# Splitting the conditioning sums of a trunk kernel between VectorE and TensorE, with the first transfers reordered

## The chip, the cores and the metric

The kernel runs on one core of a Trainium2 chip. TensorE multiplies matrices, VectorE, ScalarE and GpSimd work elementwise, and SyncE, ScalarE and GpSimd issue transfers (DMA). The metric is the time of one execution in microseconds; lower is better. Times before: 563.4 us, median of three runs (563.24 to 563.43).

## The reference

One layer of a trunk on 512 rows of 1024 channels, all float32. Cut to what the change touches:

```python
c_act = silu(c)                                     # c has 1024 numbers
mod = c_act @ w_ada + b_ada                         # w_ada is 1024 x 6144
sh1, sc1, g1, sh2, sc2, g2 = split(mod, 6)          # 1024 each
h = rmsnorm(x, norm1_g) * (1 + sc1) + sh1
proj = h @ w_in                                     # 1024 x 2048: columns [B | C | h | v]
# then: gated convolution and causal pooling -> y_mix; x = x + g1 * (y_mix @ w_out)
# then: a second modulated norm, a grouped top-2 mixture of 16 experts, a final norm
```

The first modulated norm needs `sh1` and `sc1`, which is the product of `c_act` with the first 2048 columns of `w_ada`, 8 MB of weights; each element of them is used once.

## The kernel before, in words

The kernel is written as one program for each engine, with semaphores between them; the order within an engine is the order of the code. Tiles have 128 partitions. `ring` has six slots of 2 MB, through which all large weights go.

The part that the change touches is the start, up to the first tile of the input projection:

- SyncE issues in one queue: four small parameter transfers (`prm`), the four row tiles of x (512 KB each), eight transfers of 1 MB of `w_ada` (two of its eight 128-row chunks each, first for `sh1`, `j = 0`, then for `sc1`, `j = 1`), then eight transfers of 1 MB of `w_in` in the order v, C, h, B (two halves each). ScalarE issues `pool_w`, the router's weights and bias and `norm2_g` ahead of its first computation.
- ScalarE forms `c_act` (silu), then for each tile of x the sum of squares (L504), then after VectorE's mean a square root (L507), and after VectorE's reciprocal root the scaled rows (L511), in the buffer `yT`.
- TensorE transposes these into eight banks (L1210); ScalarE copies the eight banks to `yT` (L515) once all are done.
- VectorE, from the reciprocal root on, forms the conditioning sums: sixteen times `acc = weights * c_act[k] + acc` over 128x1024 (L741), eight for `j = 0` and eight for `j = 1`. That leaves a partial sum for each of the 128 partitions; TensorE adds the partitions with eight 128x1 matmuls against ones for each `j` (L1219). VectorE then forms `mod1`, shift and scale by channel (L757, L758).
- Each channel chunk k is modulated by VectorE (L768), split in a high part by ScalarE (L529) and a low part by VectorE (L764), and the first projection tile takes three matmuls for each k: high by high, low by high, high by low (L1248). The weights are split in the same manner: ScalarE L523, GpSimd L419.

From there on 16 projection tiles, 8 tiles of the output projection, the second norm, routing and the experts follow; the later sums (`j = 2` to 5) are dealt out between them on VectorE, and wait on counters (`ada_ok`) that the change renumbers.

Of the kernel before, what the change touches and what calls it, by code (L numbers as in the profile page):

```python
# [14 lines left out]
P = 128  # L15
# [4 lines left out]
def hybrid_block(nc, x, c, w_in, conv_w, pool_w, pool_scale, w_out, norm1_g, norm2_g,  # L20
# [21 lines left out]
    with ctx:  # L42
# [3 lines left out]
        def sem(name):  # L46
# [62 lines left out]
        final_bc = yflat[:, 3 * D:4 * D]  # L109
        xg = [scale2_bc[:, :], shift2_bc[:, :]]  # L110
# [28 lines left out]
        ada1_in = [sem(f"ada1_in{i}") for i in range(8)]  # L139
# [5 lines left out]
        brow_in = [sem(f"brow_in{i}") for i in range(6)]  # L145
# [3 lines left out]
        sq_ok, ms_ok, root_ok, rstd_ok, xn_ok, xT_pe, xT_ok = (  # L149
            sem(n) for n in ("sq_ok", "ms_ok", "root_ok", "rstd_ok", "xn_ok", "xT_pe", "xT_ok"))  # L150
        mod1_ok, half_done, act_ev, dve_ev = (
            sem(n) for n in ("mod1_ok", "half_done", "act_ev", "dve_ev"))
        pooled_ok, pool_pe, pool_ev, bc_pe, bc_ev, scale_ok = (
            sem(n) for n in ("pooled_ok", "pool_pe", "pool_ev", "bc_pe", "bc_ev", "scale_ok"))
        x2_ok, sq2_ok, ms2_ok, root2_ok, rstd2_ok, h2_ok = (
            sem(n) for n in ("x2_ok", "sq2_ok", "ms2_ok", "root2_ok", "rstd2_ok", "h2_ok"))
# [10 lines left out]
        icnt_ok, filled = sem("icnt_ok"), sem("filled")  # L167
# [10 lines left out]
        last_stored, low_rows, all_rows, fin_rstd, fin_stat, fin_sq, fin_root, res_ok, out_in = (  # L178
            sem(n) for n in ("last_stored", "low_rows", "all_rows", "fin_rstd", "fin_stat", "fin_sq", "fin_root", "res_ok", "out_in"))
# [22 lines left out]
        ADA_FROM, ADA_PER = 5, 3  # L202
        BEFORE_MIX = 24
# [3 lines left out]
        MIX_ORDER = list(range(NC, KD)) + list(range(NC))  # L207

# [53 lines left out]
        def _(sp):  # L262
            def ada(j, half, to, signals, ks):
                src = w_ada[0, half * 4 * P:(half * 4 + 4) * P, j * D:(j + 1) * D].rearrange("(k p) n -> p k n", p=P)
                for q in range(0, 4, ks):
# [3 lines left out]
            rows = 2 * KD  # L269
            sp.dma_start(prm[0:KD, :], c.rearrange("b (k p) -> (b k) p", p=P)).then_inc(prm_in, 16)  # L270
            sp.dma_start(prm[KD:rows, :], norm1_g.rearrange("b (k p) -> (b k) p", p=P)).then_inc(prm_in, 16)
            sp.dma_start(prm[rows:rows + TAPS * NC, :],
                         conv_w.rearrange("l k (i p) -> (l k i) p", p=P)).then_inc(prm_in, 16)
            sp.dma_start(prm[rows + TAPS * NC:32, :], pool_scale.rearrange("l (i p) -> (l i) p", p=P)).then_inc(prm_in, 16)
# [5 lines left out]
            ada(1, 1, 3, ada1_in[6:8], 2)  # L280
            for n, m in enumerate(WORDER):
                if m == "h":
                    sp.wait_ge(ada_ok, 4)
                if m == "B":
                    sp.wait_ge(ada_ok, 8)
                g = GROUP[m]
                for half in range(2):
                    sp.dma_start(ring_w[WSLOT[m]][:, 4 * half:4 * half + 4, :],
                                 w_in[0, half * 4 * P:(half + 1) * 4 * P, g * CW:(g + 1) * CW]
                                 .rearrange("(k p) n -> p k n", p=P)).then_inc(win_in[n][half], 16)  # L290
            for j in range(2, 5):
                for half in range(2):
                    n = 2 * (j - 2) + half
                    if n == 2:
                        sp.wait_ge(lhs_low, 2 * NG)
                    else:
                        sp.wait_ge(ada_ok, {0: 12, 1: 16}.get(n, 4 * (n + 2)))
                    ada(j, half, ADA_SLOTS[j][half], [ada2_in[n]], 4)
            for half in range(2):
                sp.wait_ge(ada_ok, (32, 36)[half])  # L300
# [10 lines left out]
            sp.wait_ge(ada_ok, 40)  # L311
# [5 lines left out]
            sp.wait_ge(ada_ok, 44)  # L317
# [4 lines left out]
            sp.wait_ge(ada_ok, 48)  # L322
# [56 lines left out]
        def _(pool):  # L379
# [7 lines left out]
            for j in range(2):  # L387
                pool.wait_ge(acc_zero, j + 1)
                pool.dma_start(acc[0:1, j, :], b_ada[:, j * D:(j + 1) * D]).then_inc(brow_in[j], 16)
# [101 lines left out]
        def _(act):  # L491

            rows = 2 * KD
            act.dma_start(pool_w_sb, pool_w[0].rearrange("g c d -> c g d")).then_inc(poolw_in, 16)
            act.dma_start(wr[:, :, :], w_router.rearrange("(k p) e -> p k e", p=P)).then_inc(router_in, 16)
            act.dma_start(bias_bc[:, :], router_bias.rearrange("(a e) -> a e", a=1).to_broadcast([P, E])).then_inc(router_in, 16)
            act.dma_start(scale2_bc[:, :], norm2_g.to_broadcast([P, D])).then_inc(norm2_in, 16)

            act.wait_ge(prmT_ok, 1)
            nc.scalar.activation(c_act[:], prmT[:, 0:KD], ACT.Silu).then_inc(cact_ok, 1)  # L500

            for t in range(NT):
                act.wait_ge(x_in[t], 16)
                nc.scalar.activation(yflat[:, t * D:(t + 1) * D], x_sb[:, t, :], ACT.Square,  # L504
# [5 lines left out]
            for t in range(NT):  # L510
                nc.scalar.activation(yflat[:, t * D:(t + 1) * D], x_sb[:, t, :], ACT.Copy,  # L511
                                     scale=stat[:, 2, t:t + 1]).then_inc(xn_ok, 1)
# [12 lines left out]
            for b in range(2):  # L525
                split_half(b)
            for k in range(KD):
                act.wait_ge(hT_full, k + 1)
                nc.scalar.activation(hT[0][:, k, :], yT[:, k, :], ACT.Copy).then_inc(rhs_high, 1)  # L529

# [172 lines left out]
        def _(dve):  # L703
# [13 lines left out]
            def inverse_root(cols, signal):  # L717
# [6 lines left out]
                V.tensor_tensor(r, r, w, ALU.mult).then_inc(signal, 1)  # L724
# [5 lines left out]
            def ada(j, k):  # L730

                n = 8 * j + k
                if j < 2:
                    dve.wait_ge(ada1_in[n // 2], 16)
                else:
                    dve.wait_ge(ada2_in[(n - 16) // 4], 16)
                if k == 0:
# [10 lines left out]
            V.reciprocal(icnt[:], icnt[:]).then_inc(icnt_ok, 1)  # L748
# [3 lines left out]
            for j in range(2):  # L752
                for k in range(KD):
                    ada(j, k)
# [3 lines left out]
            V.scalar_tensor_tensor(out=mod1[:, 1, :], in0=bank[7][:, KD:2 * KD], scalar=1.0, in1=prmT[:, KD:2 * KD],  # L758
# [3 lines left out]
            def norm_low(k):  # L762
                dve.wait_ge(rhs_high, k + 1)
                V.tensor_tensor(hT[1][:, k, :], yT[:, k, :], as_f32(hT[0][:, k, :]), ALU.subtract).then_inc(rhs_low, 1)  # L764

            for k in range(KD):
# [3 lines left out]
                if k:  # L770
                    norm_low(k - 1)
            norm_low(KD - 1)

            todo = [(j, k) for j in range(2, 6) for k in range(KD)]
            dve.wait_ge(icnt_ok, 1)
# [80 lines left out]
            def norm2_root(n, lo, hi):  # L856
# [3 lines left out]
                inverse_root(slice(lo, hi), rstd2_ok)  # L860
                dve.wait_ge(rstd2_ok, n)
# [315 lines left out]
            def final_rows(pair):  # L1177
                dve.wait_ge(fin_stat, pair + 1)
                dve.wait_ge(fin_root, pair + 1)
                inverse_root(slice(2 * pair, 2 * pair + 2), fin_rstd)  # L1180
                dve.wait_ge(fin_rstd, pair + 1)
# [18 lines left out]
        def _(pe):  # L1200
# [7 lines left out]
            for k in range(KD):  # L1208
                for t in range(NT):
                    last = nc.tensor.transpose(bank[k][:, t * P:(t + 1) * P],  # L1210
                                               yflat[:, t * D + k * P:t * D + (k + 1) * P], ident[:])
                last.then_inc(xT_pe, 1)

            pe.wait_ge(const_ok, 2)
            pe.wait_ge(xT_ok, KD)
            for j in range(2):
                pe.wait_ge(ada_ok, 8 * (j + 1))
                for k in range(KD):
# [247 lines left out]
```

## Time and profile before

| | |
|---|---|
| median of three runs | 563.4 us |
| the profiled execution: its own time / its span | 563.07 / 561.4 us |
| mean granted TensorE clock over the span | 0.936 |
| TensorE busy | 468.3 us (83%) |
| VectorE busy | 469.2 us (84%) |
| ScalarE busy | 311.3 us (55%) |
| GpSimd busy | 126.0 us (22%) |
| HBM traffic | 298 GB/s over the span |

In the views, PE is TensorE's matmuls and PEld its weight loads, DVE is VectorE, ACT ScalarE, POOL GpSimd, and SPq, ACTq and POOLq are the sequencers that issue transfers. A granted clock of 1.0 is 2.4 GHz and 0.5 is 1.2 GHz. Up to the first change of level that the trace holds, the clock column shows 1.00 whatever the engine had, so there the durations tell the level. A float32 matmul stands in the trace as two records.

### The profile page before, as it was taken

To read this page: it belongs to the slowest core of one execution; us is meant where nothing else is said; L and a number is where in the kernel's file an instruction comes from. 1 tells how busy PE (TensorE), PEld (TensorE's weight loads), DVE (VectorE), ACT (ScalarE), POOL (GpSimd) and SP (SyncE) were. 2 spreads that over 40 slices of the span, in tenths; PEclk is the share of its full clock that TensorE was granted. 3 is DMA by queue.
4 is the path that set the end of the run, shared out by engine and by line. 5 is a ranking of instruction groups with operands and counts; after the bars stand their busy time and mean duration, and the time that the engine had idled before them with its cause. 6 is when DMAs were issued, how large, how long until landed. Compare 5 with 4: busy or idle time off the path is not lost.

```text
span 561.4 us, 6390 instructions
## 1 busy us (share of the span) xinstructions
PE 468.3 (83%) x2251; PEld 379.4 (68%) x2251; DVE 469.2 (84%) x485; ACT 311.3 (55%) x405; POOL 126.0 (22%) x121
## 2 busy tenths in 40 slices
PE   0337999999899984589999999999999999999600
PEld 0336778777677862477788888888888888888400
DVE  0696488999678697959999999999999999998756
ACT  2533332232424355257777788787877878776102
POOL 3022444666345410300200102010020100000240
PEclk9966999999999998599999999999999999999855
DMA  7999641756954724376999999999999999935384
GB/s 264 411 394 388 252 150 55 260 220 219 359 237 153 297 113 187 113 268 226 377 352 407 395 414 410 411 413 412 412 410 413 412 412 411 411 145 182 104 301 158
DMA packets 47510, 167.40 MB, mean 298 GB/s; under 512 B 3552, under 2 KB 4096, under 8 KB 47488
## 3 DMA queue, kind: packets, MB, share of 16 engines
q1 hardware_dynamic: 39104, 143.15, 66.2%
q0 software_dynamic: 6384, 22.57, 10.6%
q10 hardware_dynamic: 2000, 1.38, 0.9%
q8 instruction: 13, 0.21, 0.1%
q14 instruction: 9, 0.07, 0.0%
HBM read 154.52 MB, written 12.58 MB: 298 GB/s over the span
## 4 chain that ended last, share of the span: by engine, by line
PE 68%; DVE 17%; issue 4%; DMA 4%; ACT 3%; POOL 3%; SPq 0%; POOLq 0%; DVEq 0%; ACTq 0%
PE bank L1334 44%; PE bank L1248 12%; PE bank L1290 4%; DVE acc L741 4%; PE bank L1324 3%; POOL low L419 2%; DVE ring_low L833 2%; DMA x_sb<-in_x_dram 2%; DVE low L839 1%; PE bank L1273 1%; DVE yT L985 1%; DMA ring<-y_rows,slot_main 1%; PE bank L1357 1%; PE bank L1235 1%; DVE ring L1185 1%
## 5 line engine op out<-in xcount | busy, mean ns | idle before, releaser
L1334 PE MATMUL bank<-ring_low,high 128*128 128x512 f32 x384 | 120.6, 394 | 0.0
L833 DVE TENSOR_TENSOR ring_low<-ring,low 128x2048 fp32r<-128x2048 f32 x48 | 108.2, 2282 | 1.2 <-ACT low L601 1.2
L833 DVE TENSOR_TENSOR ring_low<-ring,high 128x2048 fp32r<-128x2048 f32 x48 | 108.2, 2281 | 0.0
L601 ACT ACTIVATE high<-ring 128x1024 fp32r<-128x1024 f32 x96 | 97.1, 1055 | 10.1 <-PE bank L1334 9.0
L601 ACT ACTIVATE low<-ring 128x1024 fp32r<-128x1024 f32 x96 | 96.9, 1055 | 6.1 <-PE bank L1334 5.1
L1334 PEld LDWEIGHTS bank<-ring_low,high 128*128 128x128 f32 x384 | 73.2, 191 | 15.7
L741 DVE SCALAR_TENSOR_TENSOR acc<-ring,c_act,acc 128x1024 f32<-128x1024 f32 x48 | 74.1, 1544 | 4.0
L1334 PE MATMUL bank<-high 128*128 128x512 f32 x192 | 62.2, 406 | 6.0 <-issue 3.3
L1334 PE MATMUL bank<-low,high 128*128 128x512 f32 x192 | 62.0, 401 | 3.8 <-DVE low L1085 3.1
L1334 PE MATMUL bank<-low 128*128 128x512 f32 x192 | 60.4, 392 | 0.0
L419 POOL TENSOR_TENSOR low<-ring,high 128x512 fp32r<-128x512 f32 x32 | 49.1, 1535 | 49.4 <-ACT high L523 49.4
L1334 PE MATMUL bank<-high,low 128*128 128x512 f32 x192 | 60.1, 395 | 0.0
L1248 PE MATMUL bank<-high 128*128 128x512 f32 x128 | 54.5, 425 | 4.2 <-DVE low L764 2.8
L523 ACT ACTIVATE high<-ring 128x512 fp32r<-128x512 f32 x32 | 20.2, 631 | 66.7 <-PE bank L1248 60.2
L1248 PE MATMUL bank<-low,high 128*128 128x512 f32 x128 | 50.8, 397 | 0.0
L1248 PE MATMUL bank<-high,low 128*128 128x512 f32 x128 | 50.7, 396 | 0.0
L1334 PEld LDWEIGHTS bank<-high 128*128 128x128 f32 x192 | 35.8, 194 | 13.4 <-issue 4.7
L1334 PEld LDWEIGHTS bank<-low,high 128*128 128x128 f32 x192 | 35.3, 190 | 10.9 <-DVE acc L1049 3.3
L1334 PEld LDWEIGHTS bank<-high,low 128*128 128x128 f32 x192 | 36.6, 191 | 7.9
L1334 PEld LDWEIGHTS bank<-low 128*128 128x128 f32 x192 | 36.5, 190 | 7.8
L439 POOL DMA_DIRECT2D y_rows<-acc x15 | 8.6, 574 | 136.6 <-DVE acc L1049 136.6
L1248 PEld LDWEIGHTS bank<-high 128*128 128x128 f32 x128 | 24.6, 192 | 13.2 <-issue 6.0
(170 smaller groups left out, 654.7 us busy)
## 6 DMA issues: line engine op xcount, KB each, us to landing
ring<-in_w_gate_up_dram SPq DMA_DIRECT2D x32, 2048.0 KB, 11.5
ring<-in_w_down_dram SPq DMA_DIRECT2D x16, 2048.0 KB, 12.0
ring<-in_w_ada_dram SPq DMA_DIRECT2D x8, 2048.0 KB, 10.8
ring<-in_w_ada_dram SPq DMA_DIRECT2D x8, 1024.0 KB, 17.9
ring<-in_w_in_dram SPq DMA_DIRECT2D x8, 1024.0 KB, 15.4
y_rows<-acc POOLq DMA_DIRECT2D x15, 512.0 KB, 7.0
ring<-in_w_out_dram SPq DMA_DIRECT2D x2, 2048.0 KB, 7.8
x_sb<-in_x_dram SPq DMA_DIRECT2D x4, 512.0 KB, 10.0
```

Source lines behind the costliest of these rows:

```text
L419: nc.gpsimd.tensor_tensor(wsplit[1][:, b % 2], lhs_half(b), as_f32(wsplit[0][:, b % 2]), ALU.subtract).then_inc(lhs_low, 1)
L439: pool.dma_start(y_dram[e * P:(e + 1) * P, :], y_sb[e % 2]).then_inc(stored[e % 2], 16)
L523: nc.scalar.activation(wsplit[0][:, b % 2], lhs_half(b), ACT.Copy).then_inc(lhs_high, 1)
L601: nc.scalar.activation(to, ring_k[slot_of(kind, e, odd, k // 4)][:, k % 4, :], ACT.Copy).then_inc(piece_high, 1)
L741: V.scalar_tensor_tensor(out=acc[:, j % 2, :], in0=ring_k[ADA_SLOTS[j][k // 4]][:, k % 4, :], scalar=c_act[:, k:k + 1], in1=acc[:, j % 2, ...
L833: V.tensor_tensor(two(low_k[slot][:, k:k + 2, :]), two(ring_k[slot][:, k:k + 2, :]), as_f32(pair_high[at]), ALU.subtract).then_inc(pair_lo ...
L839: V.tensor_tensor(hT[1][:, i, :], wout_half(h, i), as_f32(hT[0][:, i, :]), ALU.subtract).then_inc(rhs_low, 1)
L985: ins = V.tensor_tensor(onehot[:, :, e:e + 2, :], q.unsqueeze(3).to_broadcast([P, NT, 2, P]), iota_1[:].unsqueeze(1).unsqueeze(1).to_broad ...
L1248: last = mm(bank[n % 4][:], wsplit[w][:, b % 2, k % 4, :], hT[h][:, k, :], start=k == 0 and q == 0, stop=k == KD - 1 and q == 2)
L1290: last = mm(bank[n % 4][:], wsplit[r][:, b % 2, i % 4, :], hT[w][:, i, :], start=i == 0 and q == 0, stop=i == KD - 1 and q == 2)
L1324: last = nc.tensor.transpose(bank[5 + k // 4][:, (k % 4) * P:(k % 4 + 1) * P], xg[i][:, k * P:(k + 1) * P], ident[:])
L1334: last = mm(bank[to + h][:], left[a][:, k, :], w[:, h * HALF:(h + 1) * HALF], start=k == 0 and q == 0, stop=k == (KD if kind == GU else KF ...
```

## The change

- **Transfers.** The four `prm` transfers move from SyncE's queue to the head of ScalarE's; x is first in SyncE's. The four transfers that ScalarE issued move to SyncE, behind the projection's weights: `pool_w` ahead of h, the router's after B, `norm2_g` between the first two later blocks of `w_ada`. The first half of v is issued ahead of the last four chunks of `sc1`, which now come in four transfers of 512 KB.
- **ScalarE.** A first square root on a dummy (`root_warm`) stands ahead of the sums of squares. The scaled rows go to four buffers other than `yT`, and each bank is copied as soon as it is transposed.
- **The sums.** VectorE adds twelve chunks (eight of `j = 0`, four of `j = 1`). The last four chunks of `j = 1` are multiplied by TensorE directly, eight 128x1 matmuls for each chunk, with the weights as the stationary operand; the eight matmuls that add VectorE's partitions for `j = 1` accumulate in the same bank behind them.
- **The modulation.** Three of eight chunks (3, 5, 7) are modulated by ScalarE, and the second half of v is split between them.
- Some semaphores of VectorE for its own order are replaced by its ordering counter.

```diff
             for t in range(NT):
                 sp.dma_start(x_sb[:, t, :], x[0, t * P:(t + 1) * P, :]).then_inc(x_in[t], 16)
             ada(0, 0, 0, ada1_in[0:2], 2)
             ada(0, 1, 1, ada1_in[2:4], 2)
             ada(1, 0, 2, ada1_in[4:6], 2)
-            ada(1, 1, 3, ada1_in[6:8], 2)
             for n, m in enumerate(WORDER):
                 if m == "h":
+                    sp.wait_ge(xT_pe, KD)
+                    sp.dma_start(pool_w_sb, pool_w[0].rearrange("g c d -> c g d")).then_inc(poolw_in, 16)
                     sp.wait_ge(ada_ok, 4)
...
                 for half in range(2):
+                    if n == 0 and half == 1:
+                        ada(1, 1, 3, ada1_in[6:10], 1)
                     sp.dma_start(ring_w[WSLOT[m]][:, 4 * half:4 * half + 4, :],
...
             act.wait_ge(prmT_ok, 1)
             nc.scalar.activation(c_act[:], prmT[:, 0:KD], ACT.Silu).then_inc(cact_ok, 1)
+            act.wait_ge(const_ok, 2)
+            nc.scalar.activation(root_warm[:], ones[:, 0:1], ACT.Sqrt)
...
-            act.wait_ge(xT_pe, KD)
             for k in range(KD):
-                nc.scalar.activation(yT[:, k, :], bank[k][:], ACT.Copy).then_inc(xT_ok, 1)
+                act.wait_ge(xT_pe, k + 1)
+                nc.scalar.activation(yT[:, k, :], bank[k % (KD - 1)][:], ACT.Copy).then_inc(xT_ok, 1)
...
-            for j in range(2):
-                for k in range(KD):
-                    ada(j, k)
+            for n in range(ADA_PE_FROM):      # KD + 4 = 12
+                ada(n // KD, n % KD)
             dve.wait_ge(acc_used, 2)
...
+            def modulate(k):                  # ScalarE, for k in 3, 5, 7
+                act.wait_ge(mod1_ok, 2)
+                act.wait_ge(xT_ok, k + 1)
+                nc.scalar.activation(yT[:, k, :], yT[:, k, :], ACT.Identity, scale=mod1[:, 1, k:k + 1],
+                                     bias=mod1[:, 0, k:k + 1]).then_inc(hT_act, 1)
...
-            pe.wait_ge(xT_ok, KD)
-            for j in range(2):
-                pe.wait_ge(ada_ok, 8 * (j + 1))
-                for k in range(KD):
-                    last = mm(bank[7][:, j * KD + k:j * KD + k + 1], acc[:, j, k * P:(k + 1) * P], ones[:, 0:1],
-                              start=True, stop=True)
-                last.then_inc(acc_used, 1)
+            def row_sums(j, b):
+                pe.wait_ge(ada_ok, (KD, ADA_PE_FROM)[j])
+                for k in range(KD):
+                    last = mm(bank[b][:, k:k + 1], acc[:, j, k * P:(k + 1) * P], ones[:, 0:1],
+                              start=j == 0, stop=j == 0 or k == KD - 1)
+                last.then_inc(acc_used, 1)
+
+            def direct_sums(r):
+                pe.wait_ge(ada1_in[6 + r - 4], 16)
+                for k in range(KD):
+                    last = mm(bank[6][:, k:k + 1], ring_k[3][:, r - 4, k * P:(k + 1) * P], c_act[:, r:r + 1],
+                              start=k == 0 and r == 4, stop=False)
+                return last
+
+            row_sums(0, 7)
+            pe.wait_ge(xT_ok, KD - 1)
+            for r in range(4, KD):
+                last = direct_sums(r)
+            last.then_inc(ada_pe, 1)
+            row_sums(1, 6)
+            pe.wait_ge(xT_ok, KD)
```

TensorE between the transposes and the first projection tile, before (one program row is one matmul; L1219 adds the partitions, L1248 is the first tile):

```order
L1210 MATMUL bank<-ident,yT 128x128 x31
L1219 MATMUL bank<-ones,acc 128x1 [waits ada_ok,xT_ok,const_ok]
L1219 MATMUL bank<-ones,acc 128x1 x7
L1219 MATMUL bank<-ones,acc 128x1 [waits ada_ok]
L1219 MATMUL bank<-ones,acc 128x1 x7
L1248 MATMUL bank<-high 128x512 [waits rhs_low,lhs_low]
```

The same place after (L1269 adds the partitions, L1277 multiplies weight chunks as they land):

```order
L1258 MATMUL bank<-ident,shift_bc 128x128
L1269 MATMUL bank<-ones,acc 128x1 [waits ada_ok,cact_ok,const_ok]
L1269 MATMUL bank<-ones,acc 128x1 x7
L1277 MATMUL bank<-c_act,ring 128x1 [waits ada1_in6,xT_ok]
L1277 MATMUL bank<-c_act,ring 128x1 x7
L1277 MATMUL bank<-c_act,ring 128x1 [waits ada1_in7]
L1277 MATMUL bank<-c_act,ring 128x1 x7
L1277 MATMUL bank<-c_act,ring 128x1 [waits ada1_in8]
L1277 MATMUL bank<-c_act,ring 128x1 x7
L1277 MATMUL bank<-c_act,ring 128x1 [waits ada1_in9]
L1277 MATMUL bank<-c_act,ring 128x1 x7
L1269 MATMUL bank<-ones,acc 128x1 [waits ada_ok]
```

Thirty-two matmuls have come between the two sets of eight, each group of eight behind the landing of its chunk, and the second set stands behind all of them.

SyncE's queue at its start, before (`in_x` is x, `in_w_ada` the conditioning weights, `in_w_in` the projection's):

```order
L274 DMA prm<-in_pool_scale_dram 4x128
L276 DMA x_sb<-in_x_dram 128x1024 x4
L266 DMA ring<-in_w_ada_dram 128x2x1024 x8
L288 DMA ring<-in_w_in_dram 128x4x512 x4
L288 DMA ring<-in_w_in_dram 128x4x512 [waits ada_ok]
```

and after:

```order
L280 DMA x_sb<-in_x_dram 128x1024 x4
L276 DMA ring<-in_w_ada_dram 128x2x1024 x6
L295 DMA ring<-in_w_in_dram 128x4x512
L276 DMA ring<-in_w_ada_dram 128x1024 x4
L295 DMA ring<-in_w_in_dram 128x4x512 x3
L287 DMA work<-in_pool_w_dram 128x4x128 [waits xT_pe]
L295 DMA ring<-in_w_in_dram 128x4x512 [waits ada_ok]
```

The order of bytes up to the second half of v is the same but for that one exchange; ahead of x nothing is left.

## Rows read from the trace of the kernel before

**Rows 1.** Chain of waits, start to first tiles (start us, length us, what)

```profile
3.85 11.18 DMA x_sb<-in_x_dram
15.06 1.15 ACT yT L504 x2
16.23 0.32 ACT L507
16.55 0.97 issue
...
18.73 1.30 DVE acc L741
...
39.59 2.11 DVE acc L741
41.74 3.59 PE bank L1219 x16
...
45.62 0.99 DVE yT L768
46.64 0.64 ACT high L529
47.30 0.69 DVE low L764
...
55.02 1.28 POOL low L419
```

**Rows 2.** Stretches: length, busy us of each engine, clock, DMA share, GB/s

```profile
0.00:3.00 3.00, 0.00 (x0) 0.00 (x0) 0.00 (x0) 0.00 (x0) 2.23 (x8) 1.00 0.21 62
3.00:6.00 3.00, 0.28 (x1) 0.18 (x1) 0.19 (x1) 1.49 (x2) 2.92 (x15) 1.00 0.81 193
6.00:9.00 3.00, 0.00 (x0) 0.00 (x0) 0.00 (x0) 0.00 (x0) 0.02 (x1) 1.00 0.91 284
9.00:12.00 3.00, 0.00 (x0) 0.00 (x0) 0.00 (x0) 1.15 (x2) 0.00 (x0) 1.00 1.02 407
33.00:37.50 4.50, 3.55 (x16) 3.49 (x16) 4.19 (x4) 0.75 (x2) 0.04 (x1) 0.50 1.05 387
41.00:45.50 4.50, 3.58 (x16) 3.49 (x16) 0.83 (x3) 0.59 (x1) 1.39 (x2) 0.50 1.05 386
45.62:56.15 10.53, 8.01 (x24) 5.99 (x24) 9.17 (x16) 5.46 (x9) 2.37 (x3) 0.66 1.05 390
56.15:145.00 88.85, 87.03 (x358) 66.54 (x358) 71.21 (x63) 26.71 (x45) 47.84 (x34) 1.00 0.55 200
```

**Rows 3.** Timeline of the start: issues, x, and both halves of v

```profile
0.94 0.43 ACTq L494 DMA_DIRECT2D work<-in_pool_w_dram  x1
2.51 2.90 SPq L276 DMA_DIRECT2D x_sb<-in_x_dram  x4
38.25 0.63 ACT L523 ACTIVATE high<-ring 128x512 fp32r<-128x512 f32 x1 [4.49 <-DMA ring<-in_w_in_dram]
40.96 0.63 ACT L523 ACTIVATE high<-ring 128x512 fp32r<-128x512 f32 x1 [2.08 <-DMA ring<-in_w_in_dram]
```

**Rows 4.** DMA issues of the page: how many, KB each, us to landing

```profile
scale_bc<-in_norm_g_dram ACTq DMA_DIRECT2D x1, 512.0 KB, 9.6
work<-in_pool_w_dram ACTq DMA_DIRECT2D x1, 256.0 KB, 3.2
wr<-in_w_router_dram ACTq DMA_DIRECT2D x1, 64.0 KB, 3.0
```

**Rows 5.** By line, TensorE: duration ns min/median/max, first and last start

```profile
L1219 PEld LDWEIGHTS bank<-ones,acc x32: 288/333/338, 33.8 to 44.9; 128*128 128x128 f32 x32
L1210 PEld LDWEIGHTS bank<-ident,yT x32: 141/230/230, 23.2 to 29.3; 128*128 128x128 f32 x32
```

**Rows 6.** Timeline of TensorE's first tiles

```profile
48.14 0.77 PE L1248 MATMUL bank<-high 128*128 128x512 f32 x1 [2.83 <-DVE low L764]
50.84 0.63 PE L1248 MATMUL bank<-high 128*128 128x512 f32 x1
51.26 0.63 PE L1248 MATMUL bank<-low,high 128*128 128x512 f32 x1
57.15 0.40 PE L1248 MATMUL bank<-high 128*128 128x512 f32 x1
57.38 0.39 PE L1248 MATMUL bank<-low,high 128*128 128x512 f32 x1
```

More of the change, by code:

```diff
@@ L138, in hybrid_block @@
             sem(n) for n in ("prm_in", "router_in", "poolw_in", "norm2_in", "final_in"))
-        ada1_in = [sem(f"ada1_in{i}") for i in range(8)]
+        ada1_in = [sem(f"ada1_in{i}") for i in range(10)]
         x_in = [sem(f"x_in{t}") for t in range(NT)]
@@ L144, in hybrid_block @@
         slot_in = [sem(f"slot_in{i}") for i in range(6)]
-        brow_in = [sem(f"brow_in{i}") for i in range(6)]
+        brow01_in = sem("brow01_in")
+        brow_in = [None, None] + [sem(f"brow_in{i}") for i in range(2, 6)]
         const_ok, acc_zero, pads_ok, pool_order = (sem(n) for n in ("const_ok", "acc_zero", "pads_ok", "pool_order"))
@@ L207, in hybrid_block, with channel_full @@
         MIX_ORDER = list(range(NC, KD)) + list(range(NC))
+        def channel_full(k):
+            if k in MOD_ACT:
+                return hT_act, MOD_ACT.index(k) + 1
+            return hT_full, k + 1 - sum(a < k for a in MOD_ACT)
         def lhs_half(b):
@@ L523, in split_half, with norm_high @@
                 nc.scalar.activation(wsplit[0][:, b % 2], lhs_half(b), ACT.Copy).then_inc(lhs_high, 1)
-            for b in range(2):
-                split_half(b)
-            for k in range(KD):
-                act.wait_ge(hT_full, k + 1)
-                nc.scalar.activation(hT[0][:, k, :], yT[:, k, :], ACT.Copy).then_inc(rhs_high, 1)
+            def modulate(k):
[3 more added lines that the diff above has]
+                                     bias=mod1[:, 0, k:k + 1]).then_inc(hT_act, 1)
+            def norm_high(k):
+                act.wait_ge(*channel_full(k))
+                nc.scalar.activation(hT[0][:, k, :], yT[:, k, :], ACT.Copy).then_inc(rhs_high, 1)
+            split_half(0)
+            norm_high(0)
+            norm_high(1)
+            modulate(3)
+            norm_high(2)
+            norm_high(3)
+            modulate(5)
+            split_half(1)
+            norm_high(4)
+            norm_high(5)
+            modulate(7)
+            norm_high(6)
+            norm_high(7)
             def evacuate(n):
@@ L762, in norm_low, with modulate @@
             def norm_low(k):
+                dve.wait_ge(*channel_full(k))
                 dve.wait_ge(rhs_high, k + 1)
                 V.tensor_tensor(hT[1][:, k, :], yT[:, k, :], as_f32(hT[0][:, k, :]), ALU.subtract).then_inc(rhs_low, 1)
-            for k in range(KD):
+            def modulate(k):
                 dve.wait_ge(xT_ok, k + 1)
@@ L769, in _ @@
                                 ALU.mult, ALU.add).then_inc(hT_full, 1)
-                if k:
-                    norm_low(k - 1)
-            norm_low(KD - 1)
+            modulate(0)
+            modulate(1)
+            norm_low(0)
+            modulate(2)
+            norm_low(1)
+            norm_low(2)
+            modulate(4)
+            norm_low(3)
+            modulate(6)
+            for k in range(4, KD):
+                norm_low(k)
             todo = [(j, k) for j in range(2, 6) for k in range(KD)]
-            dve.wait_ge(icnt_ok, 1)
             def after(n):
```

95 lines of the change are left out of this document (53 added, 42 removed).

## The prediction

> **What bounds the kernel now.** I read the chain of waits first, at its start [rows 1]. It is one file: x lands, the last sum of squares ends, ScalarE loads a table and takes the root (16.23 to 17.5), VectorE works through sixteen conditioning sums from 18.73 to 41.70, TensorE adds partitions until 45.33, VectorE starts to modulate at 45.62, and the first projection matmul comes at 48.14 [rows 6]. Then the stretches [rows 2]: from 56.15 to 145 TensorE is busy 87.03 of 88.85 us, so what the start gains or loses by the end of the first tile (56.15) reaches the end one to one; everything later hangs on that work's progress, and its weights are prefetched by the same progress. Third, the landings: the halves of v land at 38.25 and 40.96 [rows 3], so the last `w_ada` chunk, which is ahead of v in the queue, had landed by about 38.25 - 2.71 = 35.5 us, while VectorE took it up at 39.59. VectorE, not the transfers, sets the pace of the sums: sixteen at 1.39 us from start to start ((39.59 - 18.73) / 15).
>
> **Part 1: the transfers come earlier.** Two things go from in front of x. Its issue moves from 2.51 to about 0.94 us, where the queue now starts [rows 3]: 1.57 us. And 512 + 256 + 64 KB that ScalarE issued at once go behind the weights [rows 4]; 0.85 MB at the 407 GB/s of 9 to 12 us is 2.1 us. Until 9 us the engines were at 0.81 and 0.91 busy for only 193 and 284 GB/s [rows 2], so the small pieces cost a little more than their bytes. I take 4.0 us for all later landings; bounds 1.6 (the issue alone) and 5.0. The second half of v then lands at 37.0. A half is 1 MB and takes 40.96 - 38.25 = 2.71 us, a 512 KB chunk half of that. The four last chunks of `sc1`, counted back from the 37.0 - 2.7 = 34.3 of the last, land at 30.2, 31.6, 32.9 and 34.3 (the first between 29.2 and 32.6).
>
> The Trainium skill, DMA: Bandwidth & Descriptors, section "Issuing engines are not separate DMA queues", says that transfers issued by any engine run on the same 16 DMA engines and interleave. By that rule moving ScalarE's transfers behind is worth their bytes, and `prm` on another queue costs x nothing more; the trace's low rate until 9 us agrees.
>
> **Part 2: VectorE and ScalarE.** x lands 3 to 4 us earlier, and the table load in front of the real root (1.29 us from its start to the root) goes to a place where ScalarE waits. VectorE would start its sums near 14 to 15 instead of 18.73 and end twelve of them near 15 + 12 x 1.39 = 31.7. TensorE's transposes start by as much earlier, their copies run beside them, and the first set of partition sums (its `j = 0` ready near 26) is done before 30. All this is cover: what it saves is worth nothing if TensorE's queue is late behind it, which is the next step.
>
> **Part 3: the direct sums.** TensorE gets 4 x 8 new matmuls, then the eight of the second set. The trace has this form, a float32 128x128 weight load with one moving column: sixteen records for eight matmuls in 3.55 and 3.58 us, both sets at a granted clock of 0.5 [rows 2], a weight load of 333 ns each [rows 5]. The form is bound by its weight load, and one chunk costs 3.55 us whoever holds the weights. VectorE did it in 1.39. So at this price TensorE is not fed by the landings (1.35 us apart) but falls behind them: start at 30.2, four chunks 4 x 3.55 = 14.2 to 44.4, second set 3.6 to 48.0, and 0.29 to the first modulation as before: 48.3 against 45.62, 2.7 us later. VectorE has been done since about 32 and waits.
>
> The clock decides this price, and no row shows the form at full clock. The other end: the same 128x512 matmuls start 0.42 us apart at 0.5 (50.84, 51.26) and 0.23 us at 1.0 (57.15, 57.38) [rows 6], a ratio of 0.54, which makes a chunk 1.9 us. I take 3.55, since all 32 records of this form ran there, and those of the second set did not bring the clock up. TensorE will also have stood idle from some 28 to 30.2, and in the trace the clock was down at 33 after TensorE had been idle from 29.7.
>
> **Part 4: the first tile.** Before it took 10.53 us from the first modulation, with VectorE busy 9.17 [rows 2]. VectorE's work falls from 8 x (0.46 + 0.60) (steps as in the chain) by three modulations to about 8.2 us with its first ones; ScalarE has three more, beside a wait. But at half clock TensorE is the bound: first matmul 2.5 us after the modulation, eleven at 0.42 until the clock rises (here 4.7 us after the first, 48.14 to about 52.9), then thirteen at 0.23: 2.5 + 4.7 + 3.0 = 10.2, or 0.3 saved. The wait for GpSimd's split behind the tile (0.2 us before, the split started at 55.02) should go, as ScalarE is free a little earlier. Saved: 0.5. If the modulation were slower on ScalarE (its copies of 128x512 take 0.6 us each, nine of which plus three modulations are 7.3 us) the tile would still not see it.
>
> **Sum.** +2.7 - 0.5 = +2.2 us on the profiled execution's 563.07 (span 561.4 and 1.7 around it), 565.3; the median of the runs is 0.33 above that execution, so I forecast 565.5. With the landing at its bounds it is +1.2 to +4.6; the clock may rise 1 us sooner or later in the tile. Own range of this case: 563.8 to 567.8. The semaphore edits on VectorE keep as many waits as before: nothing. `pool_w`, router and `norm2_g` are used from about 60 us on, behind at most 5 MB more: hidden; without that cover each would cost its landing time of some 3 to 10 us [rows 4].
>
> **Rivals.**
>
> *A: the clock comes up under the direct sums (faster).* The place is the same queue, the price 1.9 instead of 3.55 us for a chunk. For it: TensorE is busy without a pause from 30.2 on, five sets long, where the trace never had more than one set; the transposes, which began at half clock (weight loads of 230 ns), ended at full (141 ns) within 6 us [rows 5], and the first tile got it 4.7 us after its start. Against it: both sets ran and ended at 0.5. If it rises 5 us in, 22.5 of 80 records are done at 0.222, the other 57.5 take 0.12 each, 6.9 us: the sums end at 42.1 and modulation starts at 42.4, 3.2 earlier. The tile, at full clock, is bound by VectorE: 8.2 plus 1.0 of hand-over, 1.3 less than before. Sum -4.5: 558.6 + 0.3 = 558.9. If it is up from the start of them, 30.2 + 9.6 = 39.8, modulation at 40.1, -5.5 - 1.3 = -6.8: 556.6. It decides from the point where a chunk costs under 2.9 us ((45.62 - 0.29 + 0.5 - 30.2) / 5 = 3.1 for no change, 2.9 for 1 us of gain).
>
> The Trainium skill, TensorE: Matmul & The Clock Gate, Part 1, says that the default state is throttled and that sustained matmul activity releases it; read simply, that is rival A. Part 4 of the same page says that full clock "doesn't engage" for transpose mode; here it did, within L1210 (230 to 141 ns), so that restriction I give no weight, and the measured rows decide.
>
> *B: the landings hardly move (slower still).* If the stream is as late as its issue allows, the first chunk lands at 32.6, and the sum is +4.6: 568.0. Speaks for it: all other bytes are the same. Against: the bytes ahead of x are really gone.
>
> *C: the direct sums are slow but the rest gives back as much (no change).* Landing 1 us earlier than I take (the bound of 29.2), the tile 1.5 us shorter since the clock rises sooner: +2.7 - 1.0 - 1.5 = +0.2, 563.6. For it: rows of 0 to 9 us are inefficient [rows 2]. Against: both have to come together.
>
> **How the numbers follow.** Forecast 0.50, A 0.37, B 0.07, C 0.06. A measurement of this kernel tells 0.2% (1.1 us) from no change. Slower: 0.42 of the forecast, B 0.07: 0.48 after rounding down. Same: 0.07 of the forecast and C: 0.14. Faster: A and a rest of 0.01: 0.38. The likeliest alone is 565.5, 563.8 to 567.8. As A holds more than 2 in 10, the range for 8 in 10 reaches down to it: 556.3 to 567.7.
>
> **What would show it.** In the profile after: L1277's 64 records in 14.2 us at a clock of 0.5 (about 7.7 us at 1.0), its first at 29 to 32; VectorE idle from about 32 to 48 ahead of L796, put down to TensorE; modulation L808 first at 48.3; x's squares done near 12 to 13, and sums L781 from 14 to 15; v's second half landed near 37. The tile's end 2.2 us after 56.15. A first L808 before 44 with L1277 at 1.0 means A; L1277 starting at 32 or later means B. What would make the prediction wrong in another way: a change of the later part, where I say that nothing moves but the time of day.

## The result, and the profile after

| | before | changed |
|---|---|---|
| median (18 runs each) | 563.02 us | 564.32 us |
| range of the runs | 562.0 to 564.16 | 562.59 to 565.38 |
| profiled execution: own time / span | 563.07 / 561.4 | 565.0 / 563.4 |
| mean granted clock | 0.936 | 0.932 |

The ratio is 1.0022 (95% interval 1.0014 to 1.003): slower by 1.2 us, a little over half of the 2.1 us that were forecast. (The forecast of 565.5 was counted from the 563.4 of three runs; from the 563.02 of the table it is 2.5, and the 1.2 are about half.) The two profiled executions lie 1.9 apart, so the traces below hold 0.7 us more than the ratio does. The sign and the place were as forecast; the size was not.

The chain of waits of the changed kernel, start to first tile (start us, length us, what), answers [rows 1]:

```profile
11.91 17.33 DMA ring<-in_w_ada_dram
29.24 0.14 issue
29.38 13.78 PE bank L1277 x64
43.16 3.43 PE bank L1269 x16
...
46.89 0.56 DVE yT L808
47.47 0.64 ACT high L549
...
54.22 0.68 DVE low L804
54.90 0.14 issue
55.03 8.64 PE bank L1314 x36
```

Where sixteen steps of VectorE stood, there now stand a landing and 80 one-column records of TensorE. The landing ends at 29.24; the direct sums take 13.8 us, the second set of partition sums 3.4; modulation starts at 46.89 where it started at 45.62 before. VectorE has long been done, as its timeline shows (start us, us, line, what; idle before it and who ended that):

```profile
15.20 17.38 DVE L781 SCALAR_TENSOR_TENSOR acc<-ring,c_act,acc 128x1024 f32<-128x1024 f32 x12
46.61 0.17 DVE L796 COPY mod<-bank 128x8 f32<-128x8 f32 x1 [14.03 <-PE bank L1269]
```

It starts its sums 3.5 us earlier than before and then stands idle for 14.03 us, and the releaser is TensorE. The stretches that answer [rows 2] (length, busy us of PE, PEld, DVE, ACT, POOL, then granted clock, DMA share, GB/s):

```profile
26.30:28.40 2.10, 1.92 (x16) 1.86 (x16) 1.99 (x2) 0.43 (x1) 0.07 (x1) 1.00 1.04 408
29.30:43.10 13.80, 13.72 (x65) 13.75 (x65) 3.17 (x2) 0.00 (x0) 1.90 (x2) 0.50 1.05 384
43.00:46.60 3.60, 3.57 (x17) 3.49 (x17) 0.00 (x0) 0.00 (x0) 0.00 (x0) 0.50 1.05 385
```

Sixteen records of this one form took 1.92 us in the first set, where the duration shows full clock, and 3.57 in the second. The direct sums ran at 0.5 from end to end.

One thing inside the first tile was not forecast. VectorE's fifth and last modulation, and what GpSimd did then:

```profile
51.78 2.51 DVE L808 TENSOR_SCALAR yT<-yT,mod 128x512 f32<-128x512 f32 x1
51.84 1.28 POOL L433 TENSOR_TENSOR low<-ring,high 128x512 fp32r<-128x512 f32 x1 [20.35 <-ACT high L539]
53.05 0.96 POOL L425 MEMSET acc<- 128x1024 f32 x1
55.03 0.47 PE L1314 MATMUL bank<-high 128*128 128x512 f32 x1 [1.12 <-DVE low L804]
57.90 0.50 PE L1314 MATMUL bank<-high 128*128 128x512 f32 x1
```

The last row is the start of the second tile. An operation of 0.54 us took 2.51, from 51.78 to 54.29, while GpSimd's split and memset ran from 51.84 to 54.01, and TensorE stood 1.12 us for the chunk behind it. The first tile ended 11.0 us after its first modulation where it took 10.7 before (to the second tile's start), so that tile starts at 57.90 against 56.35, which was right behind GpSimd's split in [rows 1]: 1.55 us later. The rest, 505.5 against 505.1 us to the end, differs by 0.4, which is less than this part differs between traces (last section).

### The profile page after: what moved, and what is told of

The parts are those of the page before. It is cut to its first block, busy times and chain, and to the rows that moved or that the text cites. A ratio compares the mean times of both kernels' runs of the same rounds, so it can differ in the third digit from the quotient of the medians.

```text
span 563.4 us, 6524 instructions
## 1 busy us (share of the span) xinstructions
PE 479.8 (85%) x2315; PEld 390.4 (69%) x2315; DVE 464.3 (82%) x478; ACT 312.8 (56%) x409; POOL 126.3 (22%) x121
## 3 DMA queue, kind: packets, MB, share of 16 engines
q0 software_dynamic: 6384, 22.57, 10.4%
## 4 chain that ended last, share of the span: by engine, by line
PE 71%; DVE 12%; DMA 5%; issue 4%; ACT 3%; POOL 2%; SPq 2%; POOLq 0%; DVEq 0%; ACTq 0%
PE bank L1400 45%; PE bank L1314 12%; PE bank L1356 4%; DMA ring<-in_w_ada_dram 3%; PE bank L1390 3%; PE bank L1277 2%; DVE ring_low L881 2%; POOL low L433 2%; DVE low L887 1%; SPq L276 1%; PE bank L1339 1%; DVE yT L1032 1%; PE bank L1423 1%; DMA ring<-y_rows,slot_main 1%; PE bank L1301 1%
## 5 line engine op out<-in xcount | busy, mean ns | idle before, releaser
L635 ACT ACTIVATE high<-ring 128x1024 fp32r<-128x1024 f32 x96 | 97.2, 1056 | 10.7 <-PE bank L1400 9.7
L781 DVE SCALAR_TENSOR_TENSOR acc<-ring,c_act,acc 128x1024 f32<-128x1024 f32 x44 | 69.0, 1568 | 3.5
L1314 PEld LDWEIGHTS bank<-high 128*128 128x128 f32 x128 | 24.6, 192 | 13.8 <-issue 7.1
```

Of the source, the lines that this page charges most:

```text
L635: nc.scalar.activation(to, ring_k[slot_of(kind, e, odd, k // 4)][:, k % 4, :], ACT.Copy).then_inc(piece_high, 1)
L781: V.scalar_tensor_tensor(out=acc[:, j % 2, :], in0=ring_k[ADA_SLOTS[j][k // 4]][:, k % 4, :], scalar=c_act[:, k:k + 1], in1=acc[:, j % 2, ...
L1314: last = mm(bank[n % 4][:], wsplit[w][:, b % 2, k % 4, :], hT[h][:, k, :], start=k == 0 and q == 0, stop=k == KD - 1 and q == 2)
```

## Experiments

Each was timed beside the kernel before on the same chip, and the ratio is to that; experiments 1 to 4, 5 to 8 and 9 to 12 ran on three chips, so across these groups the ratios compare better than the medians. "Changed" is the changed kernel; its own ratio is 1.0022. The diffs leave out semaphore counts and the first and last flags of an accumulation where these only follow from the edit.

### 1. No direct sums

```diff
-        ADA_PE_FROM = KD + 4
+        ADA_PE_FROM = KD + 8        # all sixteen on VectorE
-            for r in range(4, KD):
-                last = direct_sums(r)
-            last.then_inc(ada_pe, 1)
```

> The changed kernel with all sixteen chunks summed by VectorE and no direct matmuls; the rest as changed. My theory (the direct sums at 3.41 to 3.55 us a chunk on TensorE are what makes the change slower, and the earlier transfers alone would have won): VectorE starts its sums at 15.2 as in the changed kernel, 16 x 1.39 = 22.2 ends them at 37.5; the second set of partition sums takes 3.5 at half clock, modulation starts near 41.3 instead of 46.9. The tile takes about 11. Time: 564.3 - 5.6 = 558.7 (557.5 to 559.8), about 4.3 below the kernel before. Rival (the modulation's new split and its collision with GpSimd are what costs, the direct sums are cover for landings that are late anyway): modulation no earlier than 45, time within 1.5 us of the changed kernel.

Measured 560.18 us, ratio 0.995 (0.9935 to 0.9966). VectorE's sums ran 14.40 to 37.33, the second set to 41.0, modulation at 41.33, as the theory had it:

```profile
14.40 22.93 DVE L781 SCALAR_TENSOR_TENSOR acc<-ring,c_act,acc 128x1024 f32<-128x1024 f32 x16
41.05 0.17 DVE L796 COPY mod<-bank 128x8 f32<-128x8 f32 x1 [3.73 <-PE bank L1269]
```

The time is 1.5 above the value expected and 0.4 above its range, yet the sign is clear: the rest of the change wins 0.5%, and the four chunks on TensorE lose that and 0.2% more. That is shown, as it is the change with this one part undone.

### 2. One direct chunk in place of four

```diff
+        ADA_PE_FROM = KD + 7
```

> Fifteen chunks on VectorE, one on TensorE. If TensorE's price for a chunk is the whole story, the one direct chunk (landed at about 33.3) runs 33.3 to 36.7 beside VectorE's last chunk (15.2 + 15 x 1.39 = 36.1), and the second set follows at 36.7: modulation at 40.5, 0.8 earlier than with sixteen on VectorE, time 557.9 (556.8 to 559.2). Rival (any direct chunk delays): modulation at 44 or later.

Measured 559.26 us, ratio 0.9927 (0.9912 to 0.9943). The time is 1.4 above the value expected and just above its range; modulation started at 40.50, as expected.

```profile
26.17 1.92 PE L1270 MATMUL bank<-ones,acc 128*128 128x1 f32 x16 [1.09 <-DVE acc L782]
33.02 3.54 PE L1278 MATMUL bank<-c_act,ring 128*128 128x1 f32 x16 [4.94 <-DMA ring<-in_w_ada_dram]
36.61 3.58 PE L1270 MATMUL bank<-ones,acc 128*128 128x1 f32 x16
```

One chunk fits between the last landing (33.02) and VectorE's end (36.55); each further one puts 3.41 us on TensorE and takes 1.39 from VectorE. Against experiment 1 the second tile starts 0.8 us earlier (51.51 against 52.34), while the two intervals of the times overlap: that one chunk beats none is shown by the start of the trace and not by the time.

### 3. The second half of v split early

```diff
             split_half(0)
+            split_half(1)
             norm_high(0)
...
             modulate(5)
-            split_half(1)
```

> The changed kernel with one line moved: ScalarE splits the second half of v as soon as it has landed, in front of the modulation, not between its steps. Theory of the tile (VectorE's modulation L808 took 2.51 us for 0.54 beside GpSimd's split of that half at 51.84 and its memset at 53.05, and TensorE then stood 1.1 us): the split runs near 38, the memset right at the first modulation as in the kernel before, TensorE's pause at chunk 4 shrinks to under 0.3, time 564.3 - 1.0 = 563.3 (562.7 to 563.8). Rival (the pause comes from ScalarE's larger load, not from GpSimd): L808 still takes over 1.5 us or TensorE still stands 0.8 us or more, time 564.3 +-0.4.

Measured 563.68 us, ratio 0.9998 (0.9986 to 1.0011); its interval lies below that of the changed kernel, 1.3 us by the two ratios. The mechanism is shown, by L808's durations (ns, min/median/max):

```profile
L808 DVE TENSOR_SCALAR yT<-yT,mod x5: 528/540/980, 47.3 to 52.6; 128x512 f32<-128x512 f32 x5
```

The maximum is 980 where it was 2511 (the 980 is the first one, beside the memset, as in the kernel before), and TensorE does not pause in the tile. From the first modulation to the second tile it took 10.4 us, against 11.0 in the changed kernel and 10.7 before. So the tile of this trace shows 0.6 of the 1.3 us; the clock rose 1.7 us later in it than in the changed kernel's (54.8 against 53.1), which may have hidden a part. Its first direct chunk landed 0.4 later, and the part behind the second tile's start was 1.0 shorter, which nothing here shows as an effect of the edit.

### 4. TensorE kept at full clock up to the direct sums

```diff
+            filler(8)               # 8 x mm(bank[5][:, 0:P], ones, ones), read by nobody
             row_sums(0, 7)
             pe.wait_ge(xT_ok, KD - 1)
+            filler(8)
             for r in range(4, KD):
```

> The changed kernel with sixteen 128x128 matmuls of ones on TensorE that nobody reads, eight ahead of the first set of partition sums and eight behind it, so that TensorE arrives at the direct sums without a pause and at full clock. Theory A (a matmul with one moving column does not hold the clock up): the clock falls to 0.5 within a few us of the direct sums' start and stays there until the first tile; the records take 0.107 us before the fall and 0.213 after, and modulation starts 1 to 3 us earlier than 46.9. Theory B (it holds it, the clock was only lost by the pause before them): all 64 records at about 0.107 to 0.12, the sums end near 38, modulation near 40, time about 558.

One run: 564.75 us. The direct sums start at 31.20 at full clock, and lose it:

```profile
31.00:34.00 3.00, 3.00 (x30) 3.00 (x29) 2.59 (x1) 0.00 (x0) 1.55 (x2) 1.00 1.03 390
35.00:43.00 8.00, 8.00 (x39) 8.00 (x39) 0.00 (x0) 0.00 (x0) 0.00 (x0) 0.50 1.06 376
```

Thirty records in 3 us, then 39 in 8. TensorE was busy by its records without a break, and the clock fell at 34.3, 3.1 us into the one-column matmuls, and stayed down to their end. That is theory A. The modulation starts at 45.71, 1.2 us earlier than in the changed kernel.

### 5. Dense matmuls between the direct ones

```diff
             for r in range(4, KD):
                 last = direct_sums(r)
+                filler(8)
```

> The kernel of the fourth experiment (sixteen unread matmuls of ones ahead of the direct sums) with eight more behind each chunk's eight one-column matmuls: twice the work in the stretch. There the clock was held to the start and fell to 0.5 at 34.3, 3.1 us into the direct sums. Theory (the one-column matmuls alone let the clock go; at full clock each record costs 0.107): if the dense ones hold it, 64 records take 6.9 us in all, a chunk 1.71 and its eight dense ones 1.71, four chunks from 31.2 to 44.9 or a little less, and modulation at 46.9, no later than in the changed kernel with twice the work; the median of L1277's weight loads is near 190 ns instead of 333. Rival (half dense is not enough): the clock falls as before, chunk plus filler take 6.8 at half clock, modulation at 53 or later and the time at 568 or more.

One run: 565.87 us. The clock held at 1.0 through the direct sums and the second set:

```profile
35.00:43.00 8.00, 8.00 (x73) 8.00 (x73) 0.00 (x0) 0.00 (x0) 0.00 (x0) 1.00 1.06 376
...
L1277 PEld LDWEIGHTS bank<-c_act,ring x64: 192/192/192, 30.3 to 42.7; 128*128 128x128 f32 x64
L1277 PE MATMUL bank<-c_act,ring x64: 169/250/250, 30.4 to 42.8; 128*128 128x1 f32 x64
```

The weight load is 192 ns where it was 333, a chunk costs 1.71 us, and modulation starts at 46.89, to the hundredth as in the changed kernel, with twice the matmuls issued. So the price of rival A (1.9) was nearly right, and its condition false: the direct sums do not bring that clock themselves.

### 6. 512 KB put back ahead of x

```diff
+            act.dma_start(mixbuf[:, 528:528 + D], norm2_g.to_broadcast([P, D])).then_inc(win_in[0][0], 16)
             act.dma_start(prm[0:KD, :], ...
```

> The changed kernel with a transfer of norm2_g (512 KB, to a buffer that nobody reads before it is overwritten) put back at the head of ScalarE's queue, as it stood in the kernel before. If a landing is worth its bytes: 0.52 MB at 407 GB/s, 1.3 us; the first direct chunk starts at 29.38 + 1.3 = 30.7, modulation at 48.2, time 564.3 + 1.3 = 565.6 (564.8 to 566.3). If the bytes ahead of x were hidden anyway (rival): first direct chunk within 0.4 us of 29.4 and the time as the changed kernel's.

Measured 564.33 us, ratio 1.001 (0.9995 to 1.0024): not to be told from the changed kernel, and the expectation of +1.3 us failed.

```profile
16.14 17.38 DVE L782 SCALAR_TENSOR_TENSOR acc<-ring,c_act,acc 128x1024 f32<-128x1024 f32 x12
29.89 13.78 PE L1278 MATMUL bank<-c_act,ring 128*128 128x1 f32 x64 [0.68 <-DMA ring<-in_w_ada_dram]
```

VectorE's sums start 0.9 us later than in the changed kernel, but the chunk that matters lands only 0.5 us later (29.89 against 29.38), hardly more than this landing differs between two traces with the same transfers (29.38 in the changed kernel, 29.79 in experiment 3). By the trace and by the ratio alike, these 512 KB ahead of x are worth at most about half of what I priced.

### 7. One direct chunk and the early split

```diff
+        ADA_PE_FROM = KD + 7        # and the edit of experiment 3
```

> One direct chunk (559.3 measured) with the early split of the second half of v. In the changed kernel that split was worth 1.3 us (L808 0.54 instead of 2.51 us and no pause of TensorE in the tile). Here the modulation starts at 40.5, the half of v lands at about 36.3, so its split at 36 to 38 is still ahead of it: time 559.3 - 1.2 = 558.1 (557.3 to 558.9). If the gain does not add: 559.3 +-0.4.

Measured 558.25 us, ratio 0.9901 (0.9862 to 0.9939). The value came as expected, but its interval overlaps that of experiment 2, and the second tile starts at 51.47 against 51.51 there. That the gains add is not shown. The landing that this kernel waited for came at 33.56, 0.54 later than in experiment 2, and its clock rose 1.4 us later (48.8 against 47.3).

### 8. All on VectorE, early split, clock held

```diff
+        ADA_PE_FROM = KD + 8        # and the edit of experiment 3
+            for n in range(KD + 2, ADA_PE_FROM):
+                pe.wait_ge(ada_ok, n)
+                filler(5)
             row_sums(1, 6)
+            filler(10)
```

> All sixteen chunks on VectorE, early split, and unread 128x128 matmuls of ones on TensorE while it waits for VectorE's last chunks and for the first modulated chunk, so that the second set of partition sums and the first tile run at full clock. The set takes 1.9 instead of 3.55 us, so modulation starts near 39.5 instead of 41.3; the tile at full clock is bound by VectorE, some 0.8 us shorter than the 10.4 of the early split. With the early split's 1.2: 560.2 - 1.2 - 1.7 - 0.8 = 556.5 (555.5 to 557.8). If the clock falls in spite of it: 559 +-0.5.

Measured 558.32 us, ratio 0.9898 (0.9867 to 0.993), 1.8 above the value expected and outside its range. The clock stayed at 1.0 and the second set took 1.95 us, but it began at 38.14, and modulation started at 40.40 and not near 39.5. VectorE's timeline:

```profile
15.08 23.01 DVE L781 SCALAR_TENSOR_TENSOR acc<-ring,c_act,acc 128x1024 f32<-128x1024 f32 x16
```

The sums took what they took in experiment 1 (22.93) and began 0.7 us later than there. I had counted 16 x 1.39 = 22.2 and left out the one sum that takes some 0.8 longer beside GpSimd's split of the first half.

### 9 and 10. Two direct chunks, and one, with the clock held

```diff
+        ADA_PE_FROM = KD + 6        # or KD + 7; and the edit of experiment 3
+            filler(17)              # or 24, ahead of the direct chunks
             for r in range(ADA_PE_FROM - KD, KD):
                 last = direct_sums(r)
+                filler(2)           # or 0
+            pe.wait_ge(ada_ok, ADA_PE_FROM - 1)
+            filler(0)               # or 5
             row_sums(1, 6)
+            filler(9)
```

> Fourteen chunks on VectorE, two direct, early split, unread dense matmuls on TensorE ahead of the direct chunks, two behind each, and nine behind the second set. At the full-clock price of 1.71 us a chunk (measured in the mixed kernel): VectorE's fourteenth ends at 15.1 + 14 x 1.39 + 0.4 = 35.0; the direct chunks run 32.0 to 33.7 and 34.1 to 35.8, the set 36.3 to 38.1, modulation at 38.3, 2.1 before the all-VectorE kernel with the clock held (40.4, 558.3). Time 556.3 (555.3 to 557.5). If the clock is lost on the way (a chunk at 3.4): modulation at 41 or later and 559 or more.

> As before it with fifteen chunks on VectorE and one direct: the direct chunk from 33.4 to 35.1, VectorE's fifteenth ends at 36.4, set to 38.3, modulation at 38.6, a shade later than with two direct. Time 556.6 (555.6 to 557.8), against 558.3 for one direct chunk without the filler: the clock is then worth 1.7 us for the direct chunk and its set alone, less where the tile was not bound by TensorE.

Two chunks: 557.78 us, ratio 0.9891 (0.9871 to 0.991), 1.5 above the value expected and outside its range; modulation started at 40.83 and not at 38.3. One chunk: 556.38 us, ratio 0.988 (0.9852 to 0.9908), as expected; modulation started at 39.00, 0.4 later than expected. TensorE's timeline with two chunks, then with one:

```profile
31.85 1.94 PE L1278 MATMUL bank<-c_act,ring 128*128 128x1 f32 x16
33.65 0.69 PE L1284 MATMUL bank<-ones 128*128 128x128 f32 x4
34.29 1.96 PE L1278 MATMUL bank<-c_act,ring 128*128 128x1 f32 x16
36.11 1.20 PE L1284 MATMUL bank<-ones 128*128 128x128 f32 x4
37.10 3.41 PE L1270 MATMUL bank<-ones,acc 128*128 128x1 f32 x16
```

```profile
33.63 1.84 PE L1278 MATMUL bank<-c_act,ring 128*128 128x1 f32 x16
35.36 1.38 PE L1284 MATMUL bank<-ones 128*128 128x128 f32 x10
36.74 1.95 PE L1270 MATMUL bank<-ones,acc 128*128 128x1 f32 x16
38.55 2.25 PE L1284 MATMUL bank<-ones 128*128 128x128 f32 x18
```

With two dense matmuls behind each chunk the clock fell at 36.1 and the second set cost 3.41; with one chunk between two dense stretches it stayed up into the first tile. The one-chunk kernel is the best that was run, 1.2% below the kernel before. Its interval overlaps those of experiments 7 to 9, so that its 556.4 is better than their 557.8 to 558.3 is likely by its trace (second tile at 48.84, against 51.47, 50.23 and 50.77 in 7, 8 and 9) and not shown by the times.

### 11. The modulation back on VectorE

```diff
-        MOD_ACT = (3, 5, 7)
+        MOD_ACT = ()                # on the kernel of experiment 7
```

> One direct chunk, early split, no filler (558.3 measured), with all eight modulations back on VectorE in the order of the kernel before. My forecast held that at half clock the tile is bound by TensorE and the split of the modulation gives nothing: then the same time, 558.3 +-0.5. Rival (VectorE bounds the tile, 8 x 1.06 = 8.5 against 7.6 us): the first tile ends up to 0.9 us later, 559.2.

Measured 559.4 us, ratio 0.9919 (0.9899 to 0.9939), beside 0.9901 of experiment 7: the intervals overlap, and the value lies at the rival's 559.2 and not at the 558.3 of my forecast. The traces put that difference elsewhere: the second tile starts at 51.52, against 51.47 in experiment 7, and the part behind it, which has the same code, took 507.0 against 505.0 us. But the clock rose 1.6 us earlier here (47.2 against 48.8), which may have made up for a slower modulation. What the split of the modulation is worth to the first tile stays open.

### 12. All on VectorE with the early split

```diff
+        ADA_PE_FROM = KD + 8        # and the edit of experiment 3, no filler
```

> All sixteen chunks on VectorE and the early split, no filler: 560.2 - 1.2 = 559.0 (558.2 to 559.8) if the early split is worth here what it was in the changed kernel. Against the same with the clock held (558.3) it says what the filler is worth: by modulation 41.3 against 40.4 and a tile 1 us shorter I expect 0.7 to 1.9 us.

Measured 560.37 us, ratio 0.9933 (0.9908 to 0.9957), where 559.0 (558.2 to 559.8) was expected: not to be told from experiment 1, as the intervals overlap. VectorE's timeline and GpSimd's:

```profile
14.97 23.74 DVE L781 SCALAR_TENSOR_TENSOR acc<-ring,c_act,acc 128x1024 f32<-128x1024 f32 x16
36.03 1.59 POOL L433 TENSOR_TENSOR low<-ring,high 128x512 fp32r<-128x512 f32 x1 [4.77 <-ACT high L539]
```

The sixteen sums took 23.74 instead of 22.93 us. The split that was moved out of the modulation now runs at 36.0 to 37.6, beside VectorE's last chunk, which is on the path here and took 2.10 us from 36.6 instead of 1.28: in this trace the collision was moved, not removed. It hangs on when the half of v lands. ScalarE took it up at 35.3 here and at 37.2 in experiment 8, whose transfers are the same, and there GpSimd's split began at 37.9 and the last chunks of VectorE took 1.28. With one or four direct chunks VectorE is at its end or done by then. Against experiment 8 the filler is worth 2 us by the ratios, whose intervals overlap; in the traces the second tile starts at 53.54 here and at 50.23 there.

## Why the forecast was right in its place and wrong in its size

**What bounds it, and the sign: right.** TensorE's queue became the bound, VectorE idle ahead of L796 (14 us) put down to TensorE, everything later shifted with the first tile. Experiment 1 undoes this one part and the kernel is 0.5% faster than before. Rival A, at 0.37, fell by the 0.5 that the changed kernel's clock shows through all 80 records, and experiment 4 shows that a pause ahead of them was not the reason; rival B fell by the landing at 29.24; rival C needed two gains of which only the landing came.

**Where the forecast failed: the sizes of its sum.** The term of +2.7 us up to the first modulation (48.3 against 45.62) measured +1.3, since the landings (part 1) and the price of a chunk (part 3) were both mis-sized; and the term of -0.5 for the first tile (part 4) measured +0.3.

**Part 1, the landings: mis-sized.** Forecast 30.2 for the first direct chunk, measured 29.38, near the early bound of 29.2. The second half of v was forecast at 37.0 and was ready for ScalarE at 36.24 in experiment 3, and between 35.3 and 37.2 in the other experiments that take it up early. The size of 4.0 us was thus 0.8 too small at the landing that counts, and its working was worse: by experiment 6 512 KB ahead of x are worth about 0.5 us at these landings and not 1.3. What the rest of the gain is, I have not isolated. The stretches narrow it: in 0 to 3, 3 to 6 and 6 to 9 us the kernel before moved 62, 193 and 284 GB/s [rows 2], the changed one 98, 333 and 387, and experiment 6, with the 512 KB ahead again, 49, 336 and 408. So the low rate of the start did not come with these 512 KB; the other transfers that moved away (`pool_w`, the router's), the place of the small `prm` ones and the pace of issue were not tried apart. x's own transfers landed in 5.2 us from issue instead of 10.0.

**Part 2, the cover: right.** VectorE's sums ran from 15.2 (forecast 14 to 15, and 15 in the sum) and were done at 32.6 (forecast 31.7), long before TensorE's queue let VectorE go on.

**Part 3, the price of a direct chunk: mis-sized.** The 3.55 us of [rows 2] are the busy time of sixteen records and hold the last one's own length of 0.35 us. In a queue without a gap a chunk costs from start to start 16 x 0.213 = 3.41. Four chunks and a set were forecast from 30.2 to 48.0, 17.8 us, and took 29.38 to 46.6, 17.2. The form "bound by its weight load, at half clock" was right, as was the full-clock price to 0.2 us.

**Part 4, the tile: wrong in sign.** Forecast 0.5 us shorter, measured 0.3 longer (11.0 against 10.7 to the second tile's start). The step took ScalarE's second split as a thing that moves to an idle place; in fact the change moved it from ahead of the modulation to the middle of it, and with it GpSimd's split and memset, beside VectorE. I counted ScalarE's instructions and not whom they release. VectorE's work in the tile did not fall from 9.17 to about 8.2 us:

```profile
46.89:57.90 11.01, 7.74 (x25) 5.74 (x25) 9.33 (x13) 7.66 (x13) 4.46 (x4) 0.72 1.05 369
```

It took 9.33, of which 2.51 are the one modulation beside GpSimd. Experiment 3 shows it and returns 1.3 us by ratio, 0.6 in its tile. That TensorE at half clock hides the new split of the modulation, experiment 11 leaves open.

**The sum.** +2.7 and -0.5 were forecast to the second tile, +1.3 and +0.3 came: 2.2 against 1.55 in the trace, and 1.2 in the time by its ratio. The two errors of the first term, 0.8 and 0.6, have one sign; that of the tile, 0.8, has the other, and hid half of them. That the forecast came no further off than it did is to that extent luck.

On the clock: the Trainium skill, TensorE: Matmul & The Clock Gate, Part 1, has it that sustained matmul activity releases the throttle. The trace of the changed kernel does not agree with that as rival A read it: TensorE ran 80 one-column records back to back, over 17 us, and the granted clock stayed at 0.5; in experiment 5 the same records, with 128-column ones between them, ran at 1.0. By the page's rule the kernel would have been faster; the measurement decides.

## What to carry to other kernels

Work that an idle engine takes over has a price on that engine. How much of it fits is said by the time between the landing of its data and the end of the work beside it, and not by how idle the engine is: here one chunk won 0.2% over none by the ratios (whose intervals overlap), and four lost 0.7%. The matrix-vector product with the weights as stationary operand cost its weight load here, 0.213 us a record at a granted clock of 0.5 and 0.107 at 1.0, and in experiment 4 the clock fell while it ran; in experiments 5, 8 and 10 matmuls that nobody reads, in TensorE's idle time, held it. When an instruction is moved, look at the engine that it releases and at what runs beside that engine at the new time.

## What the runs showed of the hardware

- While TensorE ran one-column float32 matmuls without a break, the granted clock fell from 1.0 to 0.5 (experiment 4, at 34.3 us), and in the changed kernel it did not rise in 17 us of them.
- A VectorE operation of 0.54 us took 2.51 us while GpSimd did a 1.28 us subtraction and a 0.96 us memset; a VectorE sum of 128x1024 took 2.10 us beside GpSimd's split where it took 1.28 alone (experiment 12).
- From the second tile's start to the end, with the same code from there, the fourteen traces need between 504.5 and 507.0 us. They fall in two groups by the stretch at half clock around the routing. It is 17.1 us long before and in experiments 1, 3, 7, 10 and 12, which need 504.5 to 505.6 us; it is 20.5 long in the changed kernel and in 2, 4, 5, 6, 8, 9 and 11, which need 505.4 to 507.0. The clock's rise at 233.1 or at 235.2 can be read in this row of experiment 7 and then that of experiment 11:

```profile
231.00:234.00 3.00, 3.00 (x11) 2.35 (x10) 3.00 (x3) 1.11 (x2) 0.00 (x0) 0.65 0.01 3
```

```profile
231.00:234.00 3.00, 3.00 (x8) 2.32 (x8) 3.00 (x2) 1.06 (x1) 0.00 (x0) 0.50 0.00 0
```

So up to 2.5 us of the difference between two of these traces lie behind the part that the experiments edit, and one trace of each kernel cannot settle so small a difference by its span. The start of the second tile is the better measure, and it too moves with the landings and with the time at which the clock rises.
